# Hyena transforms factored into 128-point tables with radix-2 and radix-4 steps, and the merge's modulation weights summed on VectorE inside the projection

### What does this kernel compute?

```python
mod_l = jax.nn.silu(c) @ w_ada[l] + b_ada[l]                 # (1, 1024) @ (1024, 6144)
mod_c = jax.nn.silu(c_ctx) @ w_ada[l] + b_ada[l]             # only csh1, csc1 are used
sh1, sc1, g1, sh2, sc2, g2 = jnp.split(mod_l[:, None, :], 6, axis=-1)
hl = x * (1.0 + sc1) + sh1                                   # first 2048 columns: needed by the projection
...                                                          # token mixer: hl @ w_in, three mixers, @ w_out
x = layer_norm(DN_ALPHA * x + g1 * ol, ln_g[l, 0], ln_b[l, 0])
hl = (x * (1.0 + sc2) + sh2)                                 # last 4096 columns: needed from the merge on
...                                                          # 64-expert MoE, top 8
x = layer_norm(DN_ALPHA * x + g2 * fl, ln_g[l, 1], ln_b[l, 1])

def hyena_filters(L, w1, b1, w2, b2, w3, b3, w_out, freq):   # L = 1024
    ...                                                      # three sine layers on 1024 positions, width 64
    h = (h @ w_out).reshape(L, HY_ORDER, 2, HY_CH)           # 2 orders, 2 directions, 256 channels
    h = h * jnp.exp(-t * deltas)[:, None, None, :]
    k_two = jnp.concatenate([h[:, :, 0], jnp.zeros((1, HY_ORDER, HY_CH), F32), jnp.flip(h[1:, :, 1], axis=0)], axis=0)
    return jnp.fft.rfft(k_two, axis=0)

def fft_long_conv(u, kf, skip):
    uf = jnp.fft.rfft(u, n=2 * L, axis=1)
    y = jnp.fft.irfft(uf * kf[None], n=2 * L, axis=1)[:, :L]
    return y + u * skip

def hyena_mixer(u, sconv_w, sconv_b, kf, skip):
    v, x1, x2 = jnp.split(dwconv3(u, sconv_w) + sconv_b, 3, axis=-1)
    z = fft_long_conv(v, kf[:, 0], skip[0]) * x1
    return fft_long_conv(z, kf[:, 1], skip[1]) * x2
```

### Which lines change?

The transform of 2048 points is split as 128 x 8: position 8 p + a + 4 b sits on partition p. PE multiplies by tables of 128x128 for each of four residues `a` and sums the two values of `b` in PSUM (the radix-2 step); a radix-4 step over `a`, additions and subtractions, is done on DVE. The filter's spectrum `K` (12 groups of 4 matmuls of 512 columns) and both orders of convolution (16 matmuls of 256 columns for each of two halves `r`, forward and inverse) use the same two 2 MB tables. The imaginary part of the product with the filter is made on POOL, the real part on DVE. The skip term is added to the filter at position 0 in place of a pass of its own. In `modulate` only four groups of `w_ada` remain, read from a copy whose rows are contiguous on a partition. The other 4096 columns are loaded in 16 pieces of 1 MB by POOL during the first 16 tiles of `project`; DVE multiplies and sums each over eight k, and eight matmuls with a matrix of ones at the end of `project` sum over the partitions. One of the two combinations of the filter halves moves from DVE to POOL.

```diff
-        NG = 12
+        NG = 4
...
+                sp.dma_start(w[g % NS][:].rearrange("p k n -> p (k n)"), io["w_ada1"][g]).then_inc(w_in[g % NS], 16)
+                if g == 0:
+                    sp.dma_start(wout[:], io["hf_wout"]).then_inc(wout_in, 16)
+            sp.dma_start(win[:], io["window"]).then_inc(wout_in, 16)
...
+            dve.wait_ge(wout_in, 32)
+            for t in range(NT):
+                window(t)
+            dve.wait_ge(rows_in, 16)
+        @block.gpsimd
+        def _(pool):
+            for t in range(NT):
+                for o in range(2):
+                    n = 2 * t + o
+                    pool.wait_ge(windowed, n + 1)
+                    pool.tensor_tensor(both[:, t, 1, o * CH:(o + 1) * CH], hw[:, n % 2, 0:CH], hw[:, n % 2, CH:NF],
+                                       ALU.subtract).then_inc(pool_added, 1)
...
+                    pe.matmul(banks[2 + n % 2][:], h[0][:, t:L:NT], wout[:, o * NF:(o + 1) * NF],
...
+            pe.wait_ge(mapped, 3)
+            pe.wait_ge(wout_in, 32)
+            for t in range(NT):
+                filters(t)
...
+            pe.wait_ge(copied[1], END + 2)
+            pe.wait_ge(ones_done, 1)
+            pe.wait_ge(ada_step, 16 * KD)
+            for g in range(KD):
+                if g >= 3:
+                    pe.wait_ge(row_done, g - 2)
+                b = 512 * (g % 3)
+                pe.matmul(acc[1][:, b:b + 512], ones[:], part[:, g * 512:(g + 1) * 512], start=True, stop=True).then_inc(row_sum, 1)
...
+            def ada(s, j):
+                dve.wait_ge(ada_in[s], 16 * (j + 1))
+                at = part[:, bass.ds((2 * j + s) * AC, AC)]
+                for k in range(KD):
+                    if k:
+                        dve.wait_ge(ada_step, KD * (2 * j + s) + k)
+                        ins = dve.scalar_tensor_tensor(at, wa[s][:, k, :], per["silu"][:, k:k + 1], at, ALU.mult, ALU.add)
+                    else:
+                        ins = dve.tensor_scalar(at, wa[s][:, k, :], per["silu"][:, k:k + 1], None, ALU.mult)
+                    ins.then_inc(ada_step, 1)
+                dve.wait_ge(ada_step, KD * (2 * j + s) + KD)
+                dve.sem_inc(ada_read[s], 1)
             for lo, hi, ctx_too in LOOPS:
                 for s in range(2):
                     conv(s, lo, ctx_too, 2 * lo + s, 8 * lo + 4 * s, False)
+                    if not ctx_too:
+                        ada(s, lo)
...
+            for g in range(KD):
+                dve.wait_ge(row_sum, g + 1)
+                at, b = per["rows"][:, g * 512:(g + 1) * 512], 512 * (g % 3)
+                dve.tensor_tensor(at, at, acc[1][:, b:b + 512], ALU.add).then_inc(row_done, 1)
+            dve.wait_ge(row_done, 6)
+            dve.tensor_scalar(per["rows"][:, 2048:3072], per["rows"][:, 2048:3072], 1.0, None, ALU.add)
...
+            def load_ada(s, j):
+                pool.wait_ge(ada_read[s], j)
+                pool.sem_inc(passed, 1)
+                pool.dma_start(wa[s][:].rearrange("p k n -> p (k n)"),
+                               io["w_ada2"][bass.ds(2 * j + s, 1)].rearrange("o p x -> p (o x)")).then_inc(ada_in[s], 16)
+            for s in range(2):
+                pool.dma_start(wa[s][:].rearrange("p k n -> p (k n)"), io["w_ada2"][s]).then_inc(ada_in[s], 16)
+            with pool.Fori(1, LAT_END) as j:
+                for s in range(2):
...
+        z = m.sb("z", [P, 2, 4, CH])
+        x12 = m.sb("x12", [P, 2, 2, 4, CH])
+        K = m.sb("K", [P, 2, 4, 2, NF])
+        fwd_t = m.sb("fwd", [P, 2, 4, 2, 2, P])
+        inv_t = m.sb("inv", [P, 2, 4, 2, 2, P])
+        skip = m.sb("skip", [1, NF])
+        sd = m.sb("sd", [P, 2, 2, 2, CH])
+        far = m.sb("far", [P, 2, NF])
+        prod = m.sb("prod", [P, 4, 2, CH])
+        cross = m.sb("cross", [P, 2, 4, CH])
+        D = [m.sb(f"D{r}", [P, 4, 2, CH]) for r in range(2)]
+        both = per["filters"]
+        room = both.rearrange("p t a c -> p (t a c)")
+        V = [room[:, (2 * r) * 2048:(2 * r + 1) * 2048].rearrange("p (q c n) -> p q c n", q=4, c=2) for r in range(2)]
+        Y = [room[:, (2 * r + 1) * 2048:(2 * r + 2) * 2048].rearrange("p (q c n) -> p q c n", q=4, c=2) for r in range(2)]
+        G = [m.ps(f"G{s}", 4 * 512) for s in range(2)]
+        q = {n: sems(n) for n in ("v_in x_in skip_in fwd_in inv_in skipped st group group_read far_done fwd t_read v_done crossed yim "
+                                  "d_done inv gated y_out").split()}
+        block = ctx.enter_context(nc.Block())
+        TURNS = (2, 3, 0, 1)
+        GROUPS = [(kind, r, n) for kind in range(2) for r in range(2) for n in range(3)]
+        def group_bank(g):
+            return G[g % 4 // 2][:, (g % 2) * 1024:(g % 2 + 1) * 1024]
...
+            for g in range(len(GROUPS)):
+                act.wait_ge(q["group"], g + 1)
+                if g >= 2:
+                    act.wait_ge(q["group_read"], g - 1)
+                act.copy(far[:, g % 2], group_bank(g)[:, NF:]).then_inc(q["far_done"], 1)
+            for o in range(2):
+                for r in range(2):
+                    n = 2 * o + r
+                    act.wait_ge(q["fwd"], 2 * n + 1)
+                    act.wait_ge(q["group_read"], len(GROUPS))
+                    if n:
+                        act.wait_ge(q["t_read"], n)
+                    act.copy(far[:].rearrange("p h n -> p (h n)"), G[(o + r) % 2][:, 4 * CH:]).then_inc(q["far_done"], 1)
+        @block.tensor
+        def _(pe):
+            pe.wait_ge(q["fwd_in"], 16)
+            pe.wait_ge(q["skipped"], 1)
+            for g, (kind, r, n) in enumerate(GROUPS):
+                c = kind if n < 2 else 1 - kind
+                if g >= 4:
+                    pe.wait_ge(q["group_read"], g - 3)
+                for half, a in enumerate((0, 2) if n == 0 else (1, 3)):
+                    for b in range(2):
+                        mm = pe.matmul(group_bank(g)[:, half * NF:(half + 1) * NF], fwd_t[:, r, a, b, c, :], both[:, 4 * b + a, kind, :],
+                                       start=(b == 0), stop=(b == 1))
+                mm.then_inc(q["group"], 1)
+            pe.wait_ge(q["v_in"], 16)
+            pe.wait_ge(q["group_read"], len(GROUPS))
+            for o in range(2):
+                for r in range(2):
+                    bank = G[(o + r) % 2]
+                    for i, a in enumerate(TURNS):
+                        if o and not r:
+                            pe.wait_ge(q["gated"], i + 1)
+                        for c in range(2):
+                            for b in range(2):
+                                mm = pe.matmul(bank[:, (2 * a + c) * CH:(2 * a + c + 1) * CH], fwd_t[:, r, a, b, c, :], z[:, b, a],
+                                               start=(b == 0), stop=(b == 1))
+                        if i % 2:
+                            mm.then_inc(q["fwd"], 1)
+                pe.wait_ge(q["inv_in"], 16)
+                for r in range(2):
+                    bank = G[o]
+                    pe.wait_ge(q["d_done"], 2 * o + r + 1)
+                    for a in TURNS:
+                        for b in range(2):
+                            for c in range(2):
+                                mm = pe.matmul(bank[:, (2 * a + b) * CH:(2 * a + b + 1) * CH], inv_t[:, r, a, b, c, :], D[r][:, a, c],
+                                               start=(r == 0 and b == 0 and c == 0), stop=(r == 1 and b == 1 and c == 1))
+                        if r:
+                            mm.then_inc(q["inv"], 1)
...
+            for kind in range(2):
+                for r in range(2):
+                    g = 3 * (2 * kind + r)
+                    b0, b1, b2 = (group_bank(g + n)[:, 0:NF] for n in range(3))
+                    dve.wait_ge(q["far_done"], g + 1)
+                    dve.wait_ge(q["st"], st.n)
+                    here(dve.tensor_tensor(s0, b0, far[:, (g + 0) % 2], ALU.add))
+                    v = here(dve.tensor_tensor(d0, b0, far[:, (g + 0) % 2], ALU.subtract))
+                    dve.wait_ge(q["st"], v)
+                    dve.sem_inc(q["group_read"], 1)
+                    dve.wait_ge(q["far_done"], g + 2)
+                    v = here(dve.tensor_tensor(s1, b1, far[:, (g + 1) % 2], ALU.add))
+                    dve.wait_ge(q["st"], v)
+                    dve.sem_inc(q["group_read"], 1)
+                    here(dve.tensor_tensor(K[:, r, 0, kind], s0, s1, ALU.add))
+                    here(dve.tensor_tensor(K[:, r, 2, kind], s0, s1, ALU.subtract))
+                    dve.wait_ge(q["far_done"], g + 3)
+                    v = here(dve.tensor_tensor(d1, b2, far[:, (g + 2) % 2], ALU.subtract))
+                    dve.wait_ge(q["st"], v)
+                    dve.sem_inc(q["group_read"], 1)
+                    here(dve.tensor_tensor(K[:, r, 1, kind], d0, d1, ALU.subtract if kind else ALU.add))
+                    v = here(dve.tensor_tensor(K[:, r, 3, kind], d0, d1, ALU.add if kind else ALU.subtract))
+            dve.wait_ge(q["st"], v)
```

(190 more changed lines are left out.)

81 lines of the change are left out of this document (23 added, 58 removed).

### Where does the old version spend its time?

One profiled execution on the slowest core, in us unless ns is written; L12 is line 12 of the kernel. 1 busy time (PEld: TensorE's weight loads), 2 busy tenths in 40 slices (PEclk: granted clock), 3 DMA queues, 4 the chain that ended last, 5 costly groups with the idle time before them and its releaser, 6 DMA issues. The chain is left out here.

```text
span 3281.9 us, 68199 instructions
## 1 busy us (share of the span) xinstructions
PE 2830.6 (86%) x25009; PEld 1616.3 (49%) x25010; DVE 1316.1 (40%) x2061; ACT 768.9 (23%) x1311; POOL 578.2 (18%) x585
## 2 busy tenths in 40 slices
PE   7899999899968898888857777299999999999856
PEld 2344555358857788778843333133333333333322
DVE  3322222002225565554536776433333333333336
ACT  0011111000013333322322222023323332332223
POOL 0000000000014343343312333210010000000044
PEclk9999999999979999998988888699999999999978
DMA  7422211340020011111035543266797458698767
GB/s 288 164 68 73 64 63 53 118 125 5 1 59 28 26 35 36 29 36 29 26 138 182 122 134 90 92 258 239 275 371 290 164 208 344 238 349 322 299 244 293
DMA packets 157373, 490.41 MB, mean 149 GB/s; under 512 B 16279, under 2 KB 65815, under 8 KB 139992
## 3 DMA queue, kind: packets, MB, share of 16 engines
q1 hardware_dynamic: 89528, 341.24, 29.5%
q0 software_dynamic: 25392, 84.79, 7.3%
q10 hardware_dynamic: 42224, 61.15, 4.9%
HBM read 396.32 MB, written 90.80 MB: 148 GB/s over the span
## 5 line engine op out<-in xcount | busy, mean ns | idle before, releaser
L2016 PE MATMUL ex_S<-ex_wgu,ex_xT 128*64 x1280 | 566.3, 595 | 10.0 <-DVE ex_wgu L2200 9.1
L341 PE MATMUL prj_acc<-early_hT,prj_w 128*128 128x512 f32 (+1 forms) x1024 | 412.3, 562 | 9.6 <-DVE early_hT L444 9.6
L2016 PEld LDWEIGHTS ex_S<-ex_wgu,ex_xT 128*64 128x64 f32 x1280 | 175.4, 138 | 373.9 <-issue 373.2
L2038 PE MATMUL ex_O<-ex_wd,ex_hidT 128*64 x640 | 299.1, 611 | 35.6 <-ACT ex_hidT L2076 29.5
L2040 PE MATMUL ex_O<-ex_wd,ex_hidT 128*64 128x512 f32 x640 | 299.4, 612 | 0.0
L341 PEld LDWEIGHTS prj_acc<-early_hT,prj_w 128*128 128x128 f32 x1024 | 193.6, 191 | 211.2 <-issue 196.3
L2018 PE MATMUL ex_S<-ex_wgu,ex_xT 128*64 128x512 f32 x640 | 285.1, 599 | 0.0
L2018 PE MATMUL ex_S<-route_wgu,ex_xT 128*64 128x512 f32 x640 | 281.2, 592 | 0.0
L2088 ACT COPY ex_wd<-ex_wd 128x2048 f32 x80 | 152.0, 1900 | 537.3 <-issue 455.2
L2217 DVE COPY ex_y<-ex_O 128x512 f32<-128x512 f32 x160 | 110.5, 691 | 249.9 <-PE ex_O L2040 249.9
L879 PE MATMUL sc_B<-sc_dd,sc_w 64*64 64x64 f32 x3200 | 186.6, 219 | 7.9 <-DVE sc_w L1237 5.2
(11 more groups left out here) (369 smaller groups left out, 4924.0 us busy)
## 6 DMA issues: line engine op xcount, KB each, us to landing
ex_wgu<-in_w_e_gu SPq DMA_DIRECT2D x63, 2048.0 KB, 10.1
ex_wd<-in_w_e_down SPq DMA_DIRECT2D x63, 1024.0 KB, 10.5
eslots<-ex_y ACTq DMA_DIRECT2D x80, 512.0 KB, 8.6
mod_w<-in_w_ada SPq DMA_DIRECT2D x12, 2048.0 KB, 8.5
eslots<-mg_zf SPq DMA_DIRECT2D x32, 512.0 KB, 8.8
prj_w<-in_w_in SPq DMA_DIRECT2D x27, 512.0 KB, 3.4
sc_rk<-u SPq DMA_DIRECT2D x80, 128.0 KB, 3.0
u<-prj_ut ACTq DMA_DIRECT2D x16, 512.0 KB, 3.2
```

The lines of the kernel that those rows point to most:

```text
L341: mm = pe.matmul(acc[s][:, b:b + tn], w[s][:, k, :], hT[:, k, t0:t0 + tn], start=(k == 0), stop=(k == KD - 1))
L2016: pe.matmul(S[s][0:C, :], xT[s][:, k, 0:C], wgu[:, bass.ds(n % GU, 1), k, :].rearrange("p o f -> p (o f)"), start=(k == 0), stop=(k == KD ...
L2038: pe.matmul(bank[0:C, :], hidT[:, k, 0:C], wd[:, bass.ds(n % DN, 1), k, at].rearrange("p o d -> p (o d)"), start=(k == 0), stop=(k == 1))
```

### How long did it take before?

| stretch of the profiled execution | us | what it holds |
|---|---|---|
| the whole | 3283.54 (span 3281.9) | PE busy 86% of the span, DVE 40%, ACT 23%, POOL 18%, mean granted TensorE clock 0.942 |
| 17.0 to 142.0 | 125.0 | `modulate`: PE busy 113.18, DVE 56.37, DMA share 0.70 at 255 GB/s |
| 142.0 to 560.0 | 418.0 | `project`: PE busy 409.79, DVE 98.81, ACT 54.27, DMA share 0.20 |
| 570.0 to 697.0 | 127.0 | end of `project`, then the filter transform: PE 114.42, granted clock 0.95 |
| 697.0 to 950.0 | 253.0 | rest of that, then both orders of convolution: PE 235.90, DVE 53.08, ACT 1.56, POOL 0.00, granted clock 0.98 |
| 950.0 to 1000.0 | 50.0 | start of `scan`: PE 22.77, granted clock 0.62 |

### What was predicted before the run?

PE was taken to set all three stages the change touches. The terms -53 + 7 + 8 - 85 - 8 - 136 gave -267 us, less a little for the scan's lower starting clock: 3022 us, range 2992 to 3052.

### Did it help?

The edit saved 7.5% of the run time.

The changed kernel takes 3042.36 us (median of 4 runs, 3032.94 to 3048.78), the kernel before 3286.88: a ratio of 0.9255, interval 0.9228 to 0.9282. The forecast was 3022 us, range 2992 to 3052. The profiled execution took 3038.78 us (span 3037.2).

The account below looks back on a forecast made before the run.

Parts of the forecast that it names:

- DVE's sums hide under the projection: Project: added sums cost DVE 3.9 us a tile beside 3.6 now, hidden in the 14.6 us period that PE fills.
- The strongest case for a slower kernel: Project: late 1 MB weight loads make the first sixteen tiles 32 us each, not 14.6; 3297 us; slower given 0.02.
- Row additions at the end of the projection, +7: End of project: eight row additions of 0.69 us each lie behind the last convolution, adding 7 us.
- First 2 MB table, +8: Hyena: the first 2 MB table shares the DMA with 3 MB of `u`, adding 8 us before PE starts.
- Filter spectrum, -93 with the table wait: Hyena: DVE paces the spectrum, 28 us in place of 112.8 (-85); the 8 us wait for large tables falls away.
- Convolutions, 48 us an order: Hyena: DVE's 31 us plus PE's first and last halves, copy, gate and POOL slowing; 97 for both orders, not 233 (-136).
- some slowing: Convolutions: POOL's 512-wide operation takes 1.27 us, and DVE's beside it took 1.55; included in the 48 us an order.
- Modulation, -53: Modulate: eight weight groups leave; DVE paces 16 filter steps at some 1.3 us each; projection begins near 87, 53 us earlier.
- The rest, 0: Scan to the end, code unchanged: forecast difference of 0 us.

Follow-up runs that it names:

- run 15: Not a run's label: the words say that PE had run 15 instructions of the inverse transform in the 5 us before DVE's last sum.

### Why was the prediction right, and which of its terms were wrong?

The direction was right, and the size lies in the forecast range. The main cause of the 244.5 us is that the factored transforms leave PE a fraction of its work in a stage that PE had filled: the stretch from the first filter spectrum matmul to the scan fell from 358.6 to 162.6 us (-196.0), and with the transforms changed alone the kernel won 193 us. The second cause is the modulation: eight groups of weight columns left PE's first stage and were multiplied on DVE under the projection's matmuls, so the projection starts 49.5 us earlier, and 7.7 are given back before the filter spectrum starts. With this part changed alone the kernel stood 36.8 us ahead at the scan's start and won 26 us.

- **DVE's sums hide under the projection: right.** DVE's sums of 0.48 us an operation left PE's period at 14.6 us, PE being busy 431.6 of 439.8 us with this part alone. The strongest case for a slower kernel, weight loads that stretch the tiles, did not come: a 1 MB load landed in 5.1 us (median).
- **Row additions at the end of the projection, +7: right.** DVE worked on them from 536.8 to 543.4 us, 6.6 us.
- **First 2 MB table, +8: wrong, +1.4.** The forecast had the 2 MB table share the DMA with 3 MB of activations; its 8 us are what 2 MB take at the 255 GB/s of the first stage. Here the DMA moved up to 459 GB/s, and PE's wait was 13.98 us with the transforms changed alone, against 12.58 before.
- **Filter spectrum, -93 with the table wait: wrong, -75.9.** The forecast called it DVE's, at 28 us. It is PE's, which was busy 43.3 of 44.5 us. The profile lists 96 matmul instructions for the 48 that the code issues, and a group of four matmuls takes PE 3.43 us, so a float32 matmul of 512 columns costs 0.86 us in two instructions of 0.43. The 48 would take 41 us at that pace and took 43.3, with a granted clock of 0.96 over the stretch. I had read 0.43 us as the price of one matmul of the code. The row of before already held it: 256 instructions in 112.80 us for 128 matmuls. With half of these matmuls left out the stretch fell to 26.9 us; there DVE sets it, close to the 28 that the forecast gave it. The Trainium skill ("FP8 and Floating Point Precision", TensorE Precision Notes) says that true FP32 goes four times through the array. By that an estimate is 4 x 512 / 2.4 GHz = 0.853 us a matmul, and this case agrees with its 0.86.
- **Convolutions, 48 us an order: wrong, 56.3 and then 61.5 up to the scan's first memset.** Two terms were too small. The first was the same misreading: a half of an order's transform is 32 instructions of 0.22 us on PE, 6.9 us and not 3.5. The first order took 7.3 us before DVE's first operation. Behind DVE's last sum it took 10.6, since PE then had 50 of the inverse's 64 instructions left; in the 5 us before, it had run 15 at a granted clock of 0.64. The other term was POOL: "some slowing" was five DVE operations of an order (3.25 us twice in place of 1.22; 2.63, 2.71 and 2.82 in place of 0.69, 0.69 and 0.68), 10.1 us an order by these differences, so DVE held its part for 38.4 us where the forecast had 31. With POOL's three operations moved to DVE all of them returned to 1.22 and 0.69, and the stretch of both orders fell from 117.8 to 111.4 us: the help of POOL cost more than it gave. The last order also holds the stage's end, 3.6 us behind its last gate.
- **Modulation, -53: nearly right, -49.5, with another engine in charge.** The forecast had DVE pace the sixteen filter steps at 1.3 us each. They took 1.62, with PE busy 25.95 of 26.00 us and DVE 17.04, at a granted clock of 0.56. In another execution of the same code the granted clock was 1.00, they took 1.07, and the projection began 7.9 us earlier. So the forecast -53 lies between what two executions gave, -49.5 and -57.4.
- **The rest, 0: -6.9 measured, and its cause is open.** It is the sum of -11.4 us in the experts' stretch (from its first to its last index copy), +3.4 in the one before it, and +1.1 elsewhere. The experts' stretch took 977.0 and 977.2 us in the two profiles with dense transforms, and 965.6, 964.8, 958.6 and 972.3 in the four with factored ones, its stores landing in a median of 8.6 us in the first two and 7.4 to 7.7 in the others. The scan took 742.4 to 751.7 us in no such order, and what follows the experts 181.3 to 191.7. One profile of each can't tell a lasting effect on the DMA from chance; the placement of tensors in DRAM wasn't tried.

That the total came within 20 us of the forecast, and so inside its range, is in part luck. In the profiles the terms were off by 17.1 (spectrum), 15.9 (convolutions) and 3.5 us (modulation), all too hopeful. The over-counted table and row additions (7.3 us) and the uncounted gain behind the scan's start (6.9) paid for 14 of these 36.5.

### What carries over to other kernels?

Divide the instruction count of a matmul row by the matmuls in the code before you use its time per instruction: in float32 it was two each, and the busy time of the whole row over the code's matmuls (112.80 / 128 = 0.88 us) can't be misread. Moving a product with both inputs in SBUF to an idle POOL was no gain beside a DVE that also reads two SBUF operands: price it as if the two ran one after the other. Work taken from PE's stage and hidden under a stage that PE fills anyway moved the start of that stage forward by 49.5 us here. At its end 7.7 us were given back, 6.6 of them the work that must follow the last matmul. The whole kernel, with this part alone, won no more than 26 us, so measure the whole too.

### What did the runs show of the hardware?

- **DVE and POOL took turns.** In the convolution DVE's operations with two SBUF inputs ended 1.1 us (1024 elements) and 0.55 us (512 elements) behind the end of POOL's running one, about what each takes alone or a little less, and so waited for it. POOL's waited likewise: its first product of 1024 elements began within 0.06 us of DVE's 2.29 us product, which kept its time, and took 4.49 us. Its second began while a DVE sum of two SBUF inputs ran on for 1.1 us and took 3.32. Its sum took 2.34 while the next such DVE operation waited for it. A DVE operation with one input in PSUM kept its 1.22 us beside POOL. With POOL's three operations moved to DVE, DVE's returned to 1.22 and 0.69 us. The Trainium skill ("SBUF — State Buffer", SBUF: two separate sides, and Who interferes with whom) says that a DVE instruction with two SBUF inputs contends with a GpSimd instruction that reads SBUF, and that the one that starts first keeps the shared port pair to its end; these rows agree (in three of the four pairs DVE's product had begun 0.05 to 0.06 us ahead, and POOL's waited).
- **The same matmuls ran at either clock level from one execution to the next.** Behind a short idle time (0.77 us) and sixteen transposes of two columns, the 32 instructions of the filters took 25.90 us, with a granted clock of 0.56 over the stretch (1.0 is 2.4 GHz, 0.5 is 1.2 GHz). In another execution, behind the same idle time and transposes, they took 17.13 us at 1.00. Two further profiles of the same code lie with the first (27.41 us at 0.51, 26.08 at 0.55). Windows of the first two:

```profile
55.00:81.00 26.00, 25.95 (x34) 10.17 (x33) 17.04 (x33) 0.00 (x0) 14.40 (x15) 0.56 0.00 1
```

```profile
56.00:73.00 17.00, 16.96 (x32) 8.66 (x32) 15.60 (x32) 0.00 (x0) 13.71 (x15) 1.00 0.00 0
```

  That is 8.8 us between two executions, and what decides the level is open. The changed kernel's four runs spread over 16 us, but the kernel before spread over 3 us in one set and 14 in the other, so the spread can't be put down to this. A PE that shows 25.95 of 26.00 us busy can thus still be slow: read its clock beside it.
